# A fifth head slot, gathers that deliver split pieces, and one full-precision product per scatter in a two-layer encoder with top-2-of-8 experts

**Profiler page.** How to read it: one execution, slowest core, us unless ns; L and a number is a source line. 1 busy time by engine, 2 the same in 40 slices (tenths; PEclk the granted TensorE clock), 3 DMA queues, 4 the chain that set the end, 5 groups by cost and what they waited for, 6 DMA issues and landing times.

```text
span 1365.4 us, 16254 instructions
## 1 busy us (share of the span) xinstructions
PE 1284.3 (94%) x6018; PEld 976.0 (71%) x6018; DVE 1146.5 (84%) x1076; ACT 979.2 (72%) x1020; POOL 66.5 (5%) x49
## 2 busy tenths in 40 slices
PE   9999999999988989899999999999999999999995
PEld 7977888879866867666666676666767666677653
DVE  6786644468879898899999989999998999999986
ACT  5756333356857777887888788788778878877874
POOL 2000500005001010000000000000000000000000
PEclk8998999989999999999999999999999999999998
DMA  9634655545328899999999999999999999999991
GB/s 355 258 139 139 222 186 185 185 154 185 107 79 314 318 382 368 351 369 381 398 392 385 373 353 349 376 405 392 379 382 357 346 378 407 399 374 384 402 381 64
DMA packets 59766, 421.79 MB, mean 309 GB/s; under 512 B 6897, under 2 KB 7057, under 8 KB 9505
## 3 DMA queue, kind: packets, MB, share of 16 engines
q1 hardware_dynamic: 57440, 413.16, 78.6%
q0 software_dynamic: 1856, 7.37, 1.6%
q10 hardware_dynamic: 384, 0.13, 0.0%
HBM read 418.02 MB, written 2.62 MB: 308 GB/s over the span
## 4 chain that ended last, share of the span: by engine, by line
PE 53%; DVE 32%; ACT 11%; issue 5%; POOL 0%; DVEq 0%; ACTq 0%; POOLq 0%
DVE rest L960 25%; PE ps L1571 12%; PE ps L1573 12%; PE ps L1572 12%; ACT head L590 9%; PE ps L1808 4%; PE ps L1810 3%; PE ps L1833 1%; PE ps L1824 1%; DVE hid L1002 1%; DVE hid L1015 1%; PE ps L1664 1%; DVE ye_rest L1423 1%; PE ps L1817 1%; PE ps L1863 1%
## 5 line engine op out<-in xcount | busy, mean ns | idle before, releaser
L960 DVE TENSOR_TENSOR rest<-stage,head 128x2048 fp32r<-128x2048 f32 x391 | 902.2, 2330 | 98.6 <-ACT head L590 96.9
L590 ACT ACTIVATE head<-stage 128x2048 fp32r<-128x2048 f32 x391 | 738.3, 1909 | 46.1 <-PE ps L1573 39.8
L1571 PE MATMUL ps<-head,xg_head 128*128 128x512 f32 x448 | 181.1, 404 | 0.0
L1808 PE MATMUL ps<-head,xg_head 128*128 128x512 f32 x448 | 180.9, 404 | 0.0
L1810 PE MATMUL ps<-rest,xg_head 128*64 128x512 f32 x448 | 175.8, 392 | 0.0
L1573 PE MATMUL ps<-head,xg_rest 128*128 128x512 f32 x448 | 175.1, 391 | 0.0
L1572 PE MATMUL ps<-rest,xg_head 128*128 128x512 f32 x448 | 174.8, 390 | 0.0
L1571 PE MATMUL ps<-head,hT_head 128*128 128x512 f32 x312 | 127.7, 409 | 0.0
L1573 PE MATMUL ps<-head,hT_rest 128*128 128x512 f32 x312 | 122.1, 391 | 0.0
L1572 PE MATMUL ps<-rest,hT_head 128*128 128x512 f32 x312 | 121.9, 391 | 0.0
L1808 PEld LDWEIGHTS ps<-head,xg_head 128*128 128x128 f32 x448 | 84.3, 188 | 38.3
(11 more groups left out here) (268 smaller groups left out, 1658.5 us busy)
## 6 DMA issues: line engine op xcount, KB each, us to landing
stage<-units SPq DMA_DIRECT2D x391, 1024.0 KB, 7.1
ln_rows<-ln_g POOLq DMA_DIRECT2D x4, 512.0 KB, 4.8
ln_rows<-ln_b POOLq DMA_DIRECT2D x4, 512.0 KB, 8.4
rel_bias_by_distance<-rb_rows POOLq DMA_DIRECT2D x1, 1536.0 KB, 10.8
xT_in<-x_channels SPq DMA_DIRECT2D x2, 512.0 KB, 6.6
xa<-x SPq DMA_DIRECT2D x1, 1024.0 KB, 20.7
bias<-rel_bias_by_distance POOLq DMA_DIRECT2D x1, 1024.0 KB, 11.6
out<-xa SPq DMA_DIRECT2D x4, 256.0 KB, 2.0
```

Source lines behind the costliest of these rows:

```text
L590: act.activation(head[:, k % HEAD_SLOTS, :], stage[:, k % STAGE_SLOTS, :], ACT.Copy).then_inc(head_ready, 1)
L960: dve.tensor_tensor(rest[:, k % STAGE_SLOTS, :], stage[:, k % STAGE_SLOTS, :], head[:, k % HEAD_SLOTS, :].bitcast(F32), ALU.subtract).then ...
L1571: pe.matmul(dst, lhs_head, rhs_head, start=start, stop=False, skip_group_check=True)
L1808: pe.matmul(ps[:, 0, :], x[:, n, a * CAP:(a + 1) * CAP], wh, start=(n == 0), stop=False, skip_group_check=True)
```

**Old kernel.**

- time, median of 3 runs: 1368.46 us (1368.01 to 1369.26)
- profiled execution's own time: 1367.28 us
- its span: 1365.4 us
- busy: TensorE, VectorE, ScalarE: 1284.3 us (94%), 1146.5 us (84%), 979.2 us (72%)
- mean rate of the DMA: 309 GB/s
- mean granted TensorE clock: 0.981

**Reference program.**

```python
def swiglu(x, w_gate, w_up, w_down):
    return (jax.nn.silu(x @ w_gate) * (x @ w_up)) @ w_down

def moe_swiglu(x, router_w, w_gate, w_up, w_down):
    ...
    top_vals, top_idx = lax.top_k(logits, TOP_K)
    top_w = jax.nn.softmax(top_vals, axis=-1)
    comb = jnp.sum(jax.nn.one_hot(top_idx, N_EXPERTS, dtype=jnp.float32) * top_w[..., None], axis=1)
    out = jnp.zeros((b * s, d), jnp.float32)
    for e in range(N_EXPERTS):
        ye = swiglu(xf, w_gate[e], w_up[e], w_down[e]).astype(jnp.float32)
        out = out + comb[:, e:e + 1] * ye
    return out.astype(x.dtype).reshape(b, s, d)
...
for l in range(DEPTH):
    y = hybrid_mixer(...)
    x = layer_norm(DEEPNORM_ALPHA * x + y, ln1_g[l], ln1_b[l])
    f = swiglu(...) if l % 2 == 0 else moe_swiglu(...)
    x = layer_norm(DEEPNORM_ALPHA * x + f, ln2_g[l], ln2_b[l])
```

**Modification.** The experts' stage gets a fifth slot for heads (`head5`), and ScalarE makes each head one unit further ahead in its order. From the third expert on, the gather takes the tokens from `xa`, already split once for all pieces (`token_heads`, `token_rests`), with head and rest products going to separate columns, so that one ScalarE copy takes a piece from PSUM; since `xa` holds the normed tokens times ALPHA, silu and gate divide by ALPHA. An expert's output is no longer split: ScalarE writes it once as float32 (two buffers), and scatter, close and the last scatter use one full-precision product where there were two of reduced precision. The first two experts are gathered as before. The second pass, taken only when an expert has more tokens than slots, is changed likewise; parts of it are left out here.

```diff
-        xg_head = sb("xg_head", [P, 2, KD, 2 * CAP], F32R, at=(arena + 511) // 512 * 512)
...
+        xg_at = (arena + 511) // 512 * 512
+        xg_even = sb("xg_even", [P, KD, 3 * CAP], F32R, at=xg_at)
+        sel = sb("sel", [P, TT, HALF_CAP + 2 * CAP], F32R, at=xg_at + KD * 3 * CAP * 4)
...
-        xg_rest = sb("xg_rest", [P, 2, KD, 2 * CAP], F32R)
-        sel = sb("sel", [P, TT, 2 * CAP], F32R)
+        xg_odd = sb("xg_odd", [P, KD, 3 * CAP], F32R)
+        xg_rest2 = sb("xg_rest2", [P, 2, KD, CAP], F32R, at=place["at"])
+        head5 = sb("head5", [P, UNIT], F32R)
...
-        ye_head = sb("ye_head", [P, D], F32R, at=xn_at)
-        ye_rest = sb("ye_rest", [P, D], F32R, at=xn_at + 4 * D)
+        ye = sb("ye", [P, 2, D], at=xn_at)
...
+        slots_of, last_user, used_by = [], {i: i - HEAD_SLOTS - 1 for i in range(HEAD_SLOTS + 1)}, []
+        for k in range(N_UNITS + EXPERTS * EXPERT_UNITS):
+            extra = UNIT_MOE + HEAD_SLOTS <= k < N_UNITS
+            slot = min(range(HEAD_SLOTS + extra), key=lambda i: last_user[i])
+            slots_of.append(slot)
+            used_by.append(last_user[slot])
+            last_user[slot] = k
+
+        def head_of(k):
+
+            return head5[:, :] if slots_of[k] == HEAD_SLOTS else head[:, slots_of[k], :]
...
             def split(k):
 
                 act.wait_ge(landed[k % STAGE_SLOTS], (k // STAGE_SLOTS + 1) * 16)
-                if k >= HEAD_SLOTS:
-                    act.wait_ge(unit_used, k - HEAD_SLOTS + 1)
-                act.activation(head[:, k % HEAD_SLOTS, :], stage[:, k % STAGE_SLOTS, :], ACT.Copy
+                if used_by[k] >= 0:
+                    act.wait_ge(unit_used, used_by[k] + 1)
+                act.activation(head_of(k), stage[:, k % STAGE_SLOTS, :], ACT.Copy
                                ).then_inc(head_ready, 1)
...
                         act.wait_ge(ye_ps, again * EXPERTS + e + 1)
                     else:
                         act.wait_ge(unit_used, expert_done(again, e))
-                    act.activation(ye_head[:, h * 512:(h + 1) * 512], ps[:, down_bank(e) + h, :], ACT.Copy,
-                                   scale=slot_w[:, e:e + 1]).then_inc(ye_h, 1)
+                    act.activation(ye[:, e % 2, h * 512:(h + 1) * 512], ps[:, down_bank(e) + h, :], ACT.Copy,
+                                   scale=slot_w[:, e:e + 1]).then_inc(ye_ready, 1)
...
-                act.activation(xg_head[:, half_of(s), k, piece_cols(s)], xg_sum[:, k, piece_cols(s)], ACT.Copy).then_inc(xg_h, 1)
+                n = HALF_CAP if s else CAP
+                act.activation(xg[0][:, k, s * CAP:s * CAP + n], xg_sum[:, k, s * CAP:s * CAP + n], ACT.Copy
+                               ).then_inc(xg_h, 1)
...
+            def xg_take(again, s, k):
+
+                act.wait_ge(xg_ps, piece_of(again, s, k) + 1)
+                dst, src = xg[half_of(s)][:, k, :], ps[:, piece_bank(s, k), :]
+                if not again:
+                    last = act.activation(dst, src[:, 0:3 * CAP], ACT.Copy)
...
+                last.then_inc(xg_taken, 1)
+
+            def token_heads(i):
+
+                act.wait_ge(xa_ready, 3)
+                act.activation(xt_head[:, i, :], xa[:, i, :], ACT.Copy).then_inc(xtok2_h, 1)
...
                 split(k0 + 3)
-                silu(k0 + 2, 1)
+                split(k0 + 4)
...
                 for c in range(MOE_CHUNKS):
                     if c < MOE_CHUNKS - 1:
-                        split(k0 + 3 * c + 4)
+                        split(k0 + 3 * c + 5)
                     if light(again, c):
                         hT_light_heads(g0 + c)
...
                     for s, k in GATHER.get(c - 1, ()):
-                        xg_gain(again, s, k)
-                        xg_heads(again, s, k)
+                        if s > 1 or again:
+                            xg_take(again, s, k)
+                        else:
+                            xg_gain(again, s, k)
+                            xg_heads(again, s, k)
+                    if c in TOKENS and not again:
+                        token_heads(TOKENS[c])
                     if c - 1 in END:
                         ye_heads(again, END.index(c - 1))
-                    if c < MOE_CHUNKS - 1:
-                        split(k0 + 3 * c + 5)
                     if c < MOE_CHUNKS - 2:
                         split(k0 + 3 * c + 6)
+                        split(k0 + 3 * c + 7)
...
-            def hidden_light(g):
+            def gated(dst, silus, ups, scale):
+
+                if scale:
+                    return dve.scalar_tensor_tensor(dst, ups, 1.0 / ALPHA, silus, ALU.mult, ALU.mult)
+                return dve.tensor_tensor(dst, silus, ups, ALU.mult)
+
...
-                    numbers = half_slots if p in LIGHT and not again else slots
+                    few = p in LIGHT and not again
+                    numbers = half_slots if few else slots
                     at = pos_by[:, :, column(p):column(p) + 1] if p else pos[:, :, 0:1]
                     for i in range(TT):
-                        last = dve.tensor_scalar(sel[:, i, a * CAP:(a + 1) * CAP], numbers[:, :], at[:, i, :],
-                                                 None, ALU.is_equal)
+                        last = dve.tensor_scalar(sel[:, i, sel_cols(p)], numbers[:, :], at[:, i, :], None,
+                                                 ALU.is_equal)
+                        if few:
+                            last = dve.tensor_scalar(sel[:, i, 0:HALF_CAP], numbers[:, 0:HALF_CAP], at[:, i, :], None,
+                                                     ALU.is_equal)
                 last.then_inc(sel_ready, 1)
 
...
-                for p in SETS[s]:
-                    a = p % 2
-                    whole = slice(a * CAP, (a + 1) * CAP)
-                    upper_cols = slice(a * CAP + HALF_CAP, (a + 1) * CAP)
-                    lower_cols = slice(a * CAP, a * CAP + HALF_CAP)
-                    if p in LIGHT and not again:
-                        last = dve.tensor_tensor(xg_head[:, half_of(s), k, upper_cols], xg_sum[:, k, lower_cols],
-                                                 xg_head[:, half_of(s), k, lower_cols].bitcast(F32), ALU.subtract)
-                    else:
-                        last = dve.tensor_tensor(xg_rest[:, half_of(s), k, whole], xg_sum[:, k, whole],
-                                                 xg_head[:, half_of(s), k, whole].bitcast(F32), ALU.subtract)
+                if s:
+                    last = dve.tensor_tensor(xg[0][:, k, CAP + HALF_CAP:2 * CAP], xg_sum[:, k, CAP:CAP + HALF_CAP],
+                                             xg[0][:, k, CAP:CAP + HALF_CAP].bitcast(F32), ALU.subtract)
+                else:
+                    last = dve.tensor_tensor(xg[0][:, k, RESTS], xg_sum[:, k, 0:CAP], xg[0][:, k, 0:CAP].bitcast(F32),
+                                             ALU.subtract)
                 last.then_inc(xg_ready, 1)
 
-            def ye_rests(again, e):
-
-                for h in range(2):
-                    cols = slice(h * 512, (h + 1) * 512)
-                    dve.wait_ge(ye_h, 2 * (again * EXPERTS + e) + h + 1)
-                    dve.scalar_tensor_tensor(ye_rest[:, cols], ps[:, down_bank(e) + h, :], slot_w[:, e:e + 1],
-                                             ye_head[:, cols].bitcast(F32), ALU.mult, ALU.subtract
-                                             ).then_inc(ye_ready, 1)
+            def token_rests(i):
+
+                dve.wait_ge(xtok2_h, i + 1)
+                dve.tensor_tensor(xt_rest[:, i, :], xa[:, i, :], xt_head[:, i, :].bitcast(F32), ALU.subtract
+                                  ).then_inc(xtok2_ready, 1)
 
...
+                            xg_rests(again, s, k)
+                    if c - 1 in TOKENS and not again:
+                        token_rests(TOKENS[c - 1])
                     if c - 1 in SCATTER:
                         add_tokens(again, *SCATTER[c - 1])
-                    if c - 1 in END:
-                        ye_rests(again, END.index(c - 1))
...
+            def gather_split(again, s, k):
+
+                pe.wait_ge(xtok2_ready, TT)
+                at = 2 * CAP if again else CAP + HALF_CAP
+                upper_cols = PAIR_COLS if again else slice(0, 2 * CAP)
+                for src, to, cols in ((xt_head, 0, PAIR_COLS), (xt_rest, at, upper_cols)):
+                    for i in range(TT):
+                        last = pe.matmul(ps[:, piece_bank(s, k), to:to + 2 * CAP], src[:, i, k * P:(k + 1) * P],
+                                         sel[:, i, cols], start=(i == 0), stop=(i == TT - 1), skip_group_check=True)
+                last.then_inc(xg_ps, 1)
...
             def scatter(again, e, b):
 
                 i, h = divmod(b, 2)
...
                 tok, cols = slice(i * P, (i + 1) * P), slice(h * 512, (h + 1) * 512)
                 pe.wait_ge(ye_ready, 2 * (again * EXPERTS + e) + h + 1)
```

(151 more changed lines are left out.)

16 lines of the change are left out of this document (8 added, 8 removed).

**Effect.** The edit saved 2.6% of the run time.

| | before | after |
|---|---|---|
| time, median | 1368.24 us | 1332.54 us (1331.32 to 1332.98) |
| ratio, 95% interval | | 0.9737 (0.972 to 0.9753) |
| span of the profiled execution | 1365.4 us | 1331.1 us |

The mean granted clock is 0.986, against 0.981 before, and in every stretch of the experts' stage it was 1.00, the higher of its two levels (2.4 GHz), in both traces, so the clock has no part in what the stage gained.

A forecast was written before the change was run, and what follows sets the result against it. The prediction took a ring of waits through TensorE, ScalarE and VectorE to bound the experts' stage. Its terms, -22 for the slot, -6 for VectorE's work and +14 for longer products, were summed to near -15 us: 1353 us, range 1336 to 1367.

The forecast's parts named there:

- the ring: Experts' stage: waits pass from TensorE's last wide-chunk product to ScalarE's next head, 1.92 us, and VectorE's rest, 2.29 us.
- the one free slot of four: Experts' stage: ScalarE's next head was said to wait for it; a fifth lets that head come one unit earlier.
- the 59 us: VectorE's waits for heads, 44.2 us in 600, scaled to 800 us of alternating chunks; 20 to 25 us credited.
- these 16 us: VectorE's work in the experts' stage: 22.0 us of rests lost, 6 us gained; 6 us counted as saved time.
- The longer products: TensorE: 32 full-precision products replace 32 reduced pairs, 0.4 to 0.6 us more each, 13 to 19 us in all.
- if TensorE already sets the pace: Rival, experts' stage: slot gives some 8 us, products cost the full 19 us, about 1375 us; chance of slower 0.14.
- The forecast sum: Whole kernel: slot -22, VectorE's work -6, longer products +14, stated as near -15 us.
- the first term: Experts' stage: the gain from the fifth slot and earlier heads, 20 to 25 us, entered as -22.
- a slower gate: VectorE: counted with two token rests and some selections as added work, 6 us together by estimate.

**Why the prediction had the direction right and the size wrong.**

The main cause: ScalarE made the head that VectorE needs next behind the silu in its program order, and the silu waits for TensorE. TensorE in turn waits for VectorE's gate, which stands behind the rest made from that head. The fifth slot let this head be made ahead of the silu, and that cuts the ring. With slot and order alone in the kernel before, the time was 1326.05 us, 42.4 us less (ratio 0.9685, 0.9663 to 0.9707). The two other parts of the change together gave some of it back, so that 35.7 us remained, where the prediction had forecast 15.

- **A ring through TensorE, ScalarE and VectorE, not one engine, sets the end: right.** With all of VectorE's work kept (646 instructions in the stage, against 648) and only the heads made earlier, the stage fell from 880 us, 47.4 of them idle on TensorE, to 840 us with 17.2 idle. TensorE's idle time ahead of the products that need VectorE's gate went from 38.3 to 2.5 us. With the heads as before, and gather and scatter changed, the time was 1364.94 us, only 3.5 us less than before.

- **The head in the ring waits for the one free slot of four: half right.** The kernel before shows at 900 us what that head stood behind:

```profile
900.13 0.39 ACT L634 ACTIVATE act_sb<-ps 128x256 f32<-128x256 f32 x1 [0.74 <-PE ps L1573]
900.41 1.91 ACT L590 ACTIVATE head<-stage 128x2048 fp32r<-128x2048 f32 x1
902.64 0.38 ACT L657 ACTIVATE hT_head<-ps 128x256 fp32r<-128x256 f32 x1 [0.32 <-PE ps L1833]
```

  The instruction with the wait is the silu (L634); the head follows it with no wait of its own. In this wide chunk the kernel makes silu and slot wait for the same product, so both hold the head. In a light chunk only the order does. There the slot is free by 906.66 us, when ScalarE copies the chunk's lower half (`lower_half`), since the kernel makes this copy wait for the same product as the slot:

```profile
906.66 0.60 ACT L650 ACTIVATE lower_half<-ps 64x512 fp32r<-64x512 f32 x1
908.07 0.38 ACT L652 ACTIVATE act_sb<-ps 64x256 f32<-64x256 f32 x1 [0.81 <-PE ps L1817]
908.35 1.90 ACT L590 ACTIVATE head<-stage 128x2048 fp32r<-128x2048 f32 x1
910.28 2.29 DVE L960 TENSOR_TENSOR rest<-stage,head 128x2048 fp32r<-128x2048 f32 x1 [0.59 <-ACT head L590]
```

  Between 700 and 1300 us VectorE waited 44.2 us for heads. By the two engines' timelines, 22.5 us of it (33 waits) were for a head right behind the silu of a light chunk, 5.0 us (17 waits) behind that of a wide one, and only 4.8 us (14 waits) for a head that had itself waited for TensorE; the other 11.9 us stood behind ScalarE's small tasks. With five slots but the old order the kernel took 1363.52 us: the slot by itself gave 1.4 us over the run that had neither. With the new order and four slots it took 1429.71 us, because the slot of the early head comes free only with the product that the silu waits for too, so the silu now stood behind the head. The pair of slot and order is the cause; the prediction named the slot and mentioned the order only as its use. The Trainium skill, in "PSUM — Partial Sum Buffer", section "Engine vs sequencer instructions", calls ScalarE's queue "strict FIFO". The run with five slots and the old order agrees: ScalarE stood idle for 1.80 us ahead of a silu, while the head behind it had its slot.

- **TensorE and the stream of weights have little slack, so of the 59 us that VectorE waits for heads in the stage well under half can go: the step that failed.** 20 to 25 us were credited to slot and order; 42.4 us were measured. TensorE's idle time was 47.4 us in the stage, and 30.2 us of that went. Its busy time fell as well, by 9.8 us (832.60 to 822.83) with nearly the same number of records (3617 and 3612). In a row of products each starts 0.23 us after the one before but counts as busy for 0.39 us, so the gap behind a product shows too short; the time lost in the ring was therefore larger than the gaps on TensorE showed, and this may be where the 9.8 us come from. The span itself, 1365.4 to 1324.5 us, is the safe reading. The stream of weights had room too: with slot and order alone the DMA moved 393 GB/s in the stage instead of 375.

- **VectorE loses 22 us of rests of outputs and pieces and gains 6 us of other work, and 6 of these 16 us count: near in size, wrong in reason, so partly luck.** VectorE's busy time in the stage did fall by about that much, from 810.27 to 792.17 us. Gathering the pieces already split, beside the new slot and order, was worth 6.1 us (1326.05 to 1319.95 us). But the rests of outputs were worth nothing that the time shows: put back, 11.2 us of them in VectorE's order, they did not stop the kernel from becoming 12.6 us faster than with the full-precision scatter. The gather also takes work from ScalarE: one copy of 486 ns for a piece where there were two instructions. The traces put the 6.1 us there and not on VectorE's gate: TensorE's idle time ahead of the product of a light chunk that needs ScalarE's `lower_half` fell from 14.7 to 7.4 us, while ahead of the products that need the gate it was 2.5 us without the split gather and 3.4 us with it. Whether ScalarE came to `lower_half` sooner by its own shorter work or by weights that were there sooner (its heads waited 12.0 us for them between 460 and 1300 us without the split gather, 7.1 us with it) was not separated.

- **The longer products cost 13 to 19 us: right, a little under the lower edge.** The full-precision scatter cost 12.6 us net (1332.54 against 1319.95 us with the split one), and the trace gives 0.40 us for each of 32. The Trainium skill, in "FP8 and Floating Point Precision", section "TensorE Precision Notes", says that a true float32 product takes four passes through the array. The trace agrees: 0.86 us against 0.23 us for one reduced product, a factor of 3.7. The pair of reduced products takes 0.46 us.

- **The time rises, to about 1375 us, if TensorE already sets the pace: it does so only afterwards.** In the ring TensorE had spare time, and the edits of gather and scatter gained 3.5 us. After the ring is cut TensorE is busy for 835.43 of 846 us, and the same edits lose 6.5 us (1326.05 to 1332.54 us). The longer products are the part of the change that works against it; without them the kernel took 1319.95 us. The figure does not follow from its own terms either: 8 us gained and 19 us lost make 1379 us, or 1373 us with the 6 us of VectorE.

The sum as measured, each part on top of the one before: slot and order -42.4 us, split gather -6.1 us, full-precision scatter +12.6 us, together -35.9 us (the measured change was 35.7 us). The forecast sum, -22 - 6 + 14, makes -14 us and not -15, with a 14 near the low end of its own 13 to 19; neither matters beside the 20 us by which the first term was too small.

**What to carry to other kernels.**

When a chain of waits ends at an instruction, look in the timeline at what stands just ahead of it in the same engine's order: the wait may belong to that one, and then a buffer helps only if the program order is changed with it. A buffer and an order that need each other must be priced as one step, from the stage in which the ring turns: here they gave 42.4 us together; in the kernel with gather and scatter changed, the slot alone gave 1.4 us, and with the order alone the time was 62.3 us above the kernel before. Trading two short products for one long one saved VectorE's time here, but it was paid on TensorE, with 12.6 us, once TensorE set the pace.

**What was not expected of the hardware.**

With the stage 34 us shorter the DMA moved 390 GB/s instead of 375, its busy share went from 0.96 to 0.98, and heads waited for weights, 4.4 us in 600, which no head in the stage did before. With slot and order alone it was 8.9 us in 600. The stream of weights may thus be the next limit; no run tested it. The prediction had counted on a slower gate, but with its extra scaling it took no longer to speak of: 418 ns on average between 465 and 1305 us, against 414 ns for the unscaled form:

```profile
L1078 DVE SCALAR_TENSOR_TENSOR hid<-ps,act_sb 64x256 f32<-64x256 f32 (+1 forms) x82 | 34.3, 418 | 39.8 <-ACT act_sb L685 31.1 <-ACT act_sb L667 8.6
...
L1079 DVE TENSOR_TENSOR hid<-act_sb,ps 64x256 f32<-64x256 f32 (+1 forms) x22 | 9.1, 414 | 7.3 <-ACT act_sb L685 6.2 <-ACT act_sb L667 1.1
```
